# The causal mask of the heads' score tiles: added on VectorE instead of TensorE

## The diff under test

The mask product of tiles 0 to 3 goes from TensorE, and the score product ends its group itself. VectorE adds the same mask (bfloat16, in SBUF) to the 128 diagonal columns in PSUM, waits for its own add, and takes the maximum. The fifth tile keeps its mask products. One semaphore is freed for the add by merging two others, and VectorE waits once ahead of the heads for the mask to be there.

```diff
@@ scores (TensorE)
                 if i < 4:
                     w = P * i + P
-                    pe.matmul(ps[:, bank:bank + w], Q[u][:, P * i:w], K[u][:, 0:w], start=True, stop=False)
-                    mm = pe.matmul(ps[:, bank + P * i:bank + w], identb[:], maskb[:], start=False, stop=True)
+                    mm = pe.matmul(ps[:, bank:bank + w], Q[u][:, P * i:w], K[u][:, 0:w], start=True, stop=True)
@@ top_score (VectorE)
                 bank = 512 * (2 + i % 2)
+                if i < 4:
+                    own = ps[:, bank + P * i:bank + w]
+                    dve.tensor_tensor(own, own, maskb[:], ALU.add).then_inc(sc_msk, 1)
+                    dve.wait_ge(sc_msk, p * 8 + (u * 4 + i + 1))
                 dve.tensor_reduce(mx[0:n, m:m + 1], ps[0:n, bank:bank + w], AX.X, ALU.max, negate=True).then_inc(sc_max, 1)
@@ ahead of the heads (VectorE)
             read_q(0, 0)
+            dve.wait_ge(s_cb, 3)
```

More of the change, by code:

```diff
@@ L346, in trunk @@
             "ones_ok", "x_turned", "x_read_dve", "x_read_act", "x_hi", "x_lo"))
-        s_pt_, s_pte, s_stt, s_ste = (sem(n) for n in ("par_turned", "par_read", "st_turned", "st_read"))
+        s_pt_, s_pte, sc_msk, s_ste = (sem(n) for n in ("par_turned", "par_read", "sc_masked", "st_read"))
         s_par, s_parA, s_cb = sem("par_step"), sem("par_act"), sem("masks_ok")
@@ L478, in _ @@
             sp.wait_ge(s_xt, 10)
-            sp.wait_ge(s_pt_, 2)
-            sp.wait_ge(s_stt, 1)
+            sp.wait_ge(s_pt_, 3)
             sp.wait_ge(s_cb, 3)
@@ L799, in _ @@
                                   ident[0:32, 0:32])
-            mm.then_inc(s_stt, 1)
+            mm.then_inc(s_pt_, 1)
             chunk(1, 1, KD, 256, xh, xl)
@@ L1794, in _ @@
             dve.tensor_copy(vec[:], ps[:, 2048:2048 + NV]).then_inc(s_pte, 1)
-            dve.wait_ge(s_stt, 1)
+            dve.wait_ge(s_pt_, 3)
             dve.tensor_copy(stT[:].rearrange("p k r -> p (k r)"), ps[:, 3072:3072 + 32 * KD]).then_inc(s_ste, 1)
```

## What the kernel has to compute

```python
def mla_attend(q_lat, q_rope, c_kv, k_rope, q_pos, k_pos):
    s = (jnp.einsum('bqhc,bkc->bhqk', q_lat, c_kv).astype(jnp.float32)
         + jnp.einsum('bqhr,bkr->bhqk', q_rope, k_rope).astype(jnp.float32)) * ATTN_SCALE
    mask = k_pos[None, :] <= q_pos[:, None]
    p = jax.nn.softmax(jnp.where(mask, s, -jnp.inf), axis=-1)
    return jnp.einsum('bhqk,bkc->bqhc', p.astype(c_kv.dtype), c_kv)
```

## Where the time went without the edit

| | |
|---|---|
| median of 3 runs | 1380.01 us (1379.78 to 1381.87) |
| profiled execution | 1380.4 us, span 1378.5 us, granted clock 0.999 |
| PE / DVE / ACT / POOL busy in the span | 1358.8 / 649.0 / 520.4 / 263.1 us |
| the heads, 80 to 237 us: PE / DVE / ACT busy | 153.73 / 106.84 / 96.98 of 157 us |
| DVE waits there for the mask product L900 | 24.8 us, 26 times |
| ACT waits there for the maximum L1873 | 38.3 us, 54 times |

### One profiled run, no edit

The page is one execution under the profiler, slowest core; times in us unless marked ns, Lnnn a source line. Parts: engine busy times, 40 slices in busy tenths (PEclk is TensorE's granted clock), DMA queues, the critical chain, the costliest instruction groups (busy, mean ns, idle before and its releaser), DMA issues.

```text
span 1378.5 us, 26761 instructions
## 1 busy us (share of the span) xinstructions
PE 1358.8 (99%) x10473; PEld 1282.8 (93%) x10473; DVE 649.0 (47%) x943; ACT 520.4 (38%) x838; POOL 263.1 (19%) x365
## 2 busy tenths in 40 slices
PE   9999999999999999999999999999999999999998
PEld 9877777669999999999999999999999999999997
DVE  4766676433753232233323778877532322333235
ACT  4356666322442221122223488854422211222233
POOL 0143322001640000000003415645500000000033
PEclk9999999999999999999999999999999999999999
DMA  8231110332323332232332213132233322323401
GB/s 224 66 104 26 29 28 8 90 126 64 89 68 88 103 120 68 61 90 69 96 127 69 70 37 102 62 109 75 69 89 103 117 71 61 88 72 96 142 1 66
DMA packets 181302, 111.68 MB, mean 81 GB/s; under 512 B 25976, under 2 KB 179149, under 8 KB 181232
## 3 DMA queue, kind: packets, MB, share of 16 engines
q1 hardware_dynamic: 180640, 109.93, 27.3%
q0 software_dynamic: 592, 0.79, 0.2%
HBM read 107.67 MB, written 3.02 MB: 80 GB/s over the span
## 4 chain that ended last, share of the span: by engine, by line
PE 87%; DVE 6%; ACT 3%; issue 2%; DMA 1%; SPq 1%; POOL 1%; DVEq 0%; POOLq 0%; ACTq 0%
PE ps L594 54%; PE ps L623 8%; PE ps L686 4%; PE ps L886 3%; PE ps L899 2%; DVE wl L1756 1%; PE ps L922 1%; PE ps L1101 1%; PE ps L875 1%; PE ps L968 1%; PE ps L1264 1%; PE ps L1123 1%; DVE xc L2227 1%; PE ps L1064 1%; PE ps L856 1%
## 5 line engine op out<-in xcount | busy, mean ns | idle before, releaser
L594 PE MATMUL ps<-xh,wl 128*128 128x280 f32 x1472 | 310.7, 292 | 0.0
L594 PE MATMUL ps<-xh,wh 128*128 128x280 f32 x1472 | 309.0, 291 | 0.7 <-ACT sg L1662 0.7
L594 PE MATMUL ps<-xl,wh 128*128 128x280 f32 x1472 | 308.0, 291 | 0.0
L1348 ACT ACTIVATE wh<-raw 128x2048 fp32r<-128x2048 f32 (+2 forms) x78 | 161.0, 2064 | 199.7 <-PE ps L594 179.3
L594 PEld LDWEIGHTS ps<-xh,wh 128*128 128x128 f32 x1472 | 234.2, 188 | 1.3 <-ACT sg L1662 1.1
L594 PEld LDWEIGHTS ps<-xh,wl 128*128 128x128 f32 x1472 | 234.9, 189 | 0.0
L1756 DVE TENSOR_TENSOR wl<-raw,wh 128x2048 fp32r<-128x2048 f32 (+2 forms) x78 | 197.1, 2526 | 80.4 <-ACT wh L1348 80.4
L594 PEld LDWEIGHTS ps<-xl,wh 128*128 128x128 f32 x1472 | 232.5, 188 | 0.0
L2161 DVE TENSOR_TENSOR ht<-sg,ps 128x560 f32<-128x560 f32 x44 | 32.4, 737 | 269.0 <-PE ps L594 264.8
L2363 POOL TENSOR_TENSOR acc<-xT 128x560 f32<-128x560 f32 x4 | 5.6, 1400 | 745.3 <-DVE xT L2012 648.5
L1664 ACT ACTIVATE hh<-ht 128x560 f32 (+1 forms) x44 | 29.6, 672 | 262.1 <-DVE ht L2161 262.1
(11 more groups left out here) (387 smaller groups left out, 2610.7 us busy)
## 6 DMA issues: line engine op xcount, KB each, us to landing
raw<-in_ffn_w_gu SPq DMA_DIRECT2D x176, 256.0 KB, 3.7
raw<-in_ffn_w_down SPq DMA_DIRECT2D x48, 384.0 KB, 4.3
raw<-in_lru_w_in SPq DMA_DIRECT2D x16, 512.0 KB, 4.6
Ctok<-in_cache_latent SPq DMA_DIRECT2D x48, 128.0 KB, 2.3
raw<-in_mla_w_o SPq DMA_DIRECT2D x16, 256.0 KB, 3.7
raw<-in_ffn_w_down SPq DMA_DIRECT2D x16, 256.0 KB, 5.2
raw<-in_lru_w_o SPq DMA_DIRECT2D x16, 256.0 KB, 3.1
wq<-in_mla_w_q_up SPq DMA_DIRECT2D x16, 144.0 KB, 2.4
```

The source lines that it names most:

```text
L594: mm = pe.matmul(ps[:, 1024 * jp + 512 * h:1024 * jp + 512 * h + TH], w[:, k, col:col + P], x[:, k, h * TH:(h + 1) * TH], start=(k == 0 an ...
L1348: act.activation(wh[u][:, 0:w], raw[u][:, 0:w], ACT.Copy).then_inc(hi_ok, 1)
```

## Timing with the edit

The edit cost 0.76% of the run time.

The changed kernel took 1390.89 us (median of 6, 1389.45 to 1392.42) against 1380.18 us before (median of 6): 1.0076 times as long, 95% interval 1.0065 to 1.0087. That is 10.7 us slower.

What follows compares the result with a forecast made beforehand. It took TensorE to set the pace in a pair's first head and VectorE in the second; 0.87 and 0.4 us made 1.27 a pair, 7.6 us for six, little for the first, 1.9 for the last: 9.5 us, so 1389.5 (1385.5 to 1394).

Steps and rivals of the forecast that it cites:

- The price of an add: VectorE's add on 128 PSUM columns: 0.28 us, plus 0.03 us until the maximum that waits for it, 0.31 us in all.
- three adds in series ahead of the next pair's key products: Second head, tiles 0 to 2: adds in series with gapless work, 0.93 us less one 0.06 us product, about 0.87 us.
- The fourth add: Second head: it falls into VectorE's idle time around the key read, and no cost was counted for it.
- the rotary product L1892 ends some 0.9 us later: First head: a gap absorbs part of four adds; the next scores need this product, 0.54 us of room, leaving about 0.4 us.
- 1.27 us a pair: Loss of both heads of a pair in the loop, 7.6 us for the loop's six pairs.
- little for the first: First pair: little loss, as its key products wait for no earlier head.
- 1.9 us for the last: Last pair with its tail: a loss of about 1.9 us.
- The other side: Adds fit VectorE's waits in both heads, TensorE keeps 3.8 us: 1376.2 us; faster by over 0.2% was given 4%.

## Looking back

### Why the prediction was right, and where its account was not

- Main cause: VectorE does the adds in series with what sets the pace of the heads, and a pair in the loop takes 21.85 us in place of 20.22: 0.92 us more in the second head, 0.71 in the first. VectorE's waits take up little of the adds' 18.9 us: it still stands 20.9 us ahead of them, waiting for TensorE's scores, where it stood 24.8 us ahead of the maxima. Without mask products and without adds the kernel took 1378.42 us, with the adds 1390.89 us: the adds cost 12.5 us, the products had cost 1.9 us. The forecast of 1389.5 us, slower, held: measured 1390.89 us against 1380.18.
- The price of an add was right: 0.28 us and 0.03 us until the maximum were forecast from two other operations that read PSUM; 296 ns and 0.33 us from start to start were measured.
- Second head: three adds in series ahead of the next pair's key products were forecast at 0.87 us. The products came 0.70 us later. Three times 0.33 us, less one mask product of 0.05 us, would be 0.94 us; but the reciprocal behind two of the three maxima moved closer to them by 0.11 us each, which leaves 0.72. The fourth add, which the forecast put into VectorE's idle time, cost 0.22 us behind the key products. With adds in the first head only the kernel took 1384.87 us and both stretches were again as before, so both losses come from the second head's adds. Behind the key products, TensorE stands still 0.17 us ahead of the output products, and the trace names no releaser for it. Likely it is ScalarE's copy here too: in the loop of every run with adds in the second head these products start 0.34 to 0.37 us after that copy ends, whether TensorE stands still for 0.04 us or for 0.19. No run isolated that.
- First head: the step that failed is that "the rotary product L1892 ends some 0.9 us later" and so holds the next head's scores, which gave 0.4 us. The head lost 0.71 us. The rotary product (VectorE's product of the next head's queries and the rotary factors) ended 0.42 us later in the head and 0.84 us ahead of the scores that read it. What held TensorE was the order of work on ScalarE: the late maximum of the head's last tile (tile 3) held the exponential, and behind it in ScalarE's queue stood the copy of an earlier head's turned tile, which the output products wait for. They start 0.26 us after the copy ends, before the change and after it, so this path had no room to spare before. With that copy put ahead of the exponential, the first head fell from 8.99 to 8.39 us and the kernel took 1387.89 us.
- The forecast gave 1.27 us a pair for the six pairs of the loop, little for the first and 1.9 us for the last. Counted from one second head's first scores to the next, the six took 9.8 us more (131.05 against 121.23 us). The first second head, with the first head behind it, took 1.0 us more. The last pair lost 0.6 us in its first head, which the six include, and 0.3 us from its second head's first scores to its last output product (16.89 against 16.61 us): 0.9 in place of 1.9. A low first head, a fourth add put at nothing, a high last pair and three adds priced somewhat high made a sum of 9.5 us near the 10.7 measured; that it came so near is in part luck.
- The other side, adds that fit into VectorE's waits and leave 1376.2 us, fails twice: VectorE's waits don't lie where the adds come (the adds cost both heads time, as above), and even with the products gone and no add at all the kernel took 1378.42 us, since a pair then gains 0.18 us, where eight products at 0.06 us would make 0.48.

Of the adds' cost, the wait for the add's result is the smaller part, if the prices of products and adds add up: with 64 adds that nothing waits for, and the mask products kept, a pair took 1.03 us more than before, while the adds that the maximum waits for took 1.81 us more than neither products nor adds. The Trainium skill, page "Perfetto Trace Analysis", section "Optimizing Scalar/DVE Operations", says that the second half of a recorded instruction, its write acknowledgement, overlaps with the next one. The trace agrees that there is an overlap, but a smaller one: an add that nothing waits for is recorded at 0.29 us, and the next instruction starts 0.20 to 0.21 us after it. Where the maximum waits for the add's result there is none: 0.33 us.

### What to carry to other kernels

Before work moves from one engine to another, ask for each stretch which engine sets its pace: VectorE was busy 68% of the heads' time (106.84 of 157 us) and TensorE 98%, and yet 3.83 us of each second head ran on VectorE's chain alone (131.49 to 135.32 us), and in the first head the path over VectorE and ScalarE had no room left, so that VectorE was the wrong place to put work. Then follow what else stands in order behind the late result on the next engine: a copy for another head, queued behind an exponential, cost 0.6 us a pair, and one swap gave it back. On these figures, price a small dependent operation at its full recorded time and the gap behind it, an independent one at less.

### What the runs showed of the hardware

- The maximum started 0.20 to 0.21 us after an add of 0.28 to 0.29 us that it did not wait for (an overlap of about 0.08 us), and 0.33 us after an add of 0.30 us that it did wait for (0.03 us apart). The first add wrote to SBUF, the second to PSUM.
- The reciprocal started 0.32 us after a 0.29 us maximum in the kernel before (131.49 to 131.81), though it needs nothing from it. It started 0.21 us after the same maximum where an add stands in front of it (134.28 to 134.49), and 0.20 us with adds that nothing waits for (154.42 to 154.62). The kernel without products and adds has 0.32 us again (149.22 to 149.54).
- Of the 56 places in the heads where a reciprocal directly follows a maximum, 30 of the kernel before have it start 0.03 us after the maximum's recorded end, the other 26 about 0.08 us ahead of that end; with adds in both heads all 56 overlap, and with adds in the first head alone 22 late starts stay, all in second heads. The later start stands wherever the last operation ahead of the maximum that read SBUF read it from partition 64 on (the rotary factors, or the second head's outputs); the add's mask starts at partition 0. So the adds also won back about 0.11 us in some four places of a pair. Why the gap closes was not tried.
